# Two mixtures of experts in one kernel: rows turned on another engine, padding skipped, pairs of slabs reordered, weight transfers split

### What does this kernel compute?

```python
def hierarchical_moe(h, ...):          # block 1: 4 groups x 8 experts, 2 a token
    ...
    for g in range(N_GROUPS):
        a = jnp.einsum('nd,edf->nef', hf, w_gate[g])
        b = jnp.einsum('nd,edf->nef', hf, w_up[g])
        hid = jax.nn.silu(a) * b * gates[:, g, :, None].astype(hf.dtype)
        out = out + jnp.einsum('nef,efd->nd', hid, w_down[g])

def moe_ffn(h, ...):                   # block 2: 64 experts, 8 a token
    ...                                # gates from sigmoid scores, top 4 of 8 groups, top 8
    def expert_chunk(args):
        xc, gch = args
        hg = jnp.einsum('cd,edf->cef', xc, w_eg)
        hu = jnp.einsum('cd,edf->cef', xc, w_eu)
        a = jax.nn.silu(hg) * hu * gch[..., None]
        return jnp.einsum('cef,efd->cd', a, w_ed)
    routed = lax.map(expert_chunk, (tc, gc)).reshape(T, D)
    shared = (jax.nn.silu(t @ w_sg) * (t @ w_su)) @ w_sd
    return (routed + shared).reshape(B, S, D)
```

### What does the change do?

The rows of the second mixture are stored a second time in four parts (1 KB pieces), and an item's rows are gathered part by part, so that VectorE's 32 x 32 block transposes can turn them; only the first item is still turned on TensorE. The lists hold numbers out of bounds in empty places, and gathers and stores skip those; results are now stored by an indirect transfer of GpSimd with the filled rows alone. A pair computes gate/up, gate/up, down, down, with PSUM banks of its own for each slab. The gate lists are made behind the first pair, and the first quad's rows are fetched and turned there. Two lanes of the first quad's second gate/up half are loaded during the items, and the second quad's take their place. In all quads but one, the second half of the gate/up weights is loaded in two quarters, and both down products stand ahead of both sums.

```diff
...
+            def load_last_half(n, lanes, experts):
+                for part in range(2):
+                    c0 = 1024 * part
+                    for j in lanes:
+                        sp.dma_start(quad_w[:, 1, j, c0:c0 + 1024], A[f"w{n}_pack"][bass.ds(experts[j], 1), :, 2048 + c0:3072 + c0].rearrange("o p n -> p (o n)"))\
+                            .then_inc(E((f"moe{n}_quad_loaded1", f"moe{n}_quad_loaded_last")[part]), 16)
...
+                            load_item_down(0, experts[0])
                             sp.wait_ge(E("moe2_rows_fetched0"), 16)
                             sp.wait_ge(E("moe2_experts_listed"), 1)
-                        e = sp.value_load(item_expert[0:1, bass.ds(k, 1)], min_val=0, max_val=E2 - 1)
-                        sp.dma_start(item_gate_up(s).rearrange("p k n -> p (k n)"), A["w2_pack"][bass.ds(e, 1), :, 0:4096].rearrange("o p n -> p (o n)"))\
+                        experts.append(sp.value_load(item_expert[0:1, bass.ds(k, 1)], min_val=0, max_val=E2 - 1))
+                        sp.dma_start(item_gate_up(s).rearrange("p k n -> p (k n)"), A["w2_pack"][bass.ds(experts[s], 1), :, 0:4096].rearrange("o p n -> p (o n)"))\
                             .then_inc(E(f"moe2_gate_up_loaded{s}"), 16)
+                    for s in range(2):
                         if again:
-                            sp.wait_ge(E("moe2_down_made"), k)
-                        sp.dma_start(item_down(s).rearrange("p k f n -> p (k f n)"), A["w2_pack"][bass.ds(e, 1), :, 4096:6144].rearrange("o p n -> p (o n)"))\
-                            .then_inc(E(f"moe2_down_loaded{s}"), 16)
+                            sp.wait_ge(E("moe2_down_made"), i * 2 + s)
+                        if again or s == 1:
+                            load_item_down(s, experts[s])
+                def load_item_down(s, e):
+                    sp.dma_start(item_down(s).rearrange("p k f n -> p (k f n)"), A["w2_pack"][bass.ds(e, 1), :, 4096:6144].rearrange("o p n -> p (o n)"))\
+                        .then_inc(E(f"moe2_down_loaded{s}"), 16)
                 load_pair(0, False)
                 sp.wait_ge(E("bank_filled"), last_use("shdown"))
...
                         for half in (1, 0):
                             load_down(2, half, j, e)
-                with sp.Fori(1, pairs) as i:
+                load_pair(1, True)
+                sp.wait_ge(E("bank_filled"), group_at["gates2"][2])
+                sp.wait_ge(E("moe2_experts_listed"), 1)
+                sp.wait_ge(E("xn_parts_stored"), 16)
+                sp.wait_ge(E("moe2_experts_listed"), 1)
+                for j in range(2):
+                    e = sp.value_load(item_base[0:1, j:j + 1], min_val=0, max_val=E2 - 1)
+                    load_first_half(j, first_half[j], e)
+                with sp.Fori(2, pairs) as i:
                     load_pair(i, True)
                 return pairs
+            def load_first_half(j, dst, e):
...
+                first, second = quad_experts(0), quad_experts(1)
+                lane_after("moe2_gate_up_made", pairs * 2, 1, 0, second)
+                load_last_half(2, (1,), second)
+                sp.wait_ge(E("moe2_gate_up_made"), pairs * 2 + 1)
+                for j in (2, 3):
+                    load_first_half(j, quad_w[:, 1, j, :], first[j])
+                lane_after("moe2_down_made", pairs * 2, 2, 0, first)
+                lane_after("moe2_down_made", pairs * 2 + 1, 2, 1, first)
...
+            sp.wait_ge(E("xn_parted"), 2)
+            sp.dma_start(xn_parts_dram.rearrange("(t p a) n -> p t a n", p=P, a=4), xn_parts.rearrange("p t a k w -> p t a (k w)")).then_inc(E("xn_parts_stored"), 16)
...
+                def gather_parts(k, slot, count):
+                    pool.tensor_copy(part_now[:, slot, :], part_list[:, :, bass.ds(k, 1)].rearrange("p a o -> p (a o)")).then_inc(E(f"moe2_parts_taken{slot}"), 1)
+                    pool.wait_ge(E("moe2_parts_listed"), 1)
+                    pool.wait_ge(E(f"moe2_parts_taken{slot}"), count)
+                    pool.sem_inc(E("moe2_gathers_opened"), 1)
+                    for g in range(4):
+                        pool.indirect_dma_start(xg[:, slot, 256 * g:256 * (g + 1)], None, xn_parts_dram,
+                                                bass.IndirectOffsetOnAxis(ap=part_now[:, slot, g:g + 1], axis=0), bounds_check=4 * S - 1, oob_is_err=False)\
+                            .then_inc(E(f"moe2_rows_fetched{slot}"), 16)
+                def store(j, slot, copied_, count):
+                    pool.wait_ge(E("moe2_result_copied"), copied_)
+                    pool.sem_inc(E("moe2_stores_opened"), 1)
+                    pool.tensor_copy(row_now[:, slot:slot + 1], row_list[:, bass.ds(j, 1)]).then_inc(E(f"moe2_result_rows{slot}"), 1)
+                    pool.wait_ge(E("moe2_parts_listed"), 1)
+                    pool.wait_ge(E(f"moe2_result_rows{slot}"), count)
+                    pool.sem_inc(E("moe2_stores_opened"), 1)
+                    pool.indirect_dma_start(y_dram, bass.IndirectOffsetOnAxis(ap=row_now[:, slot:slot + 1], axis=0), ysb[:, slot, :], None,
+                                            bounds_check=WHOLE * P - 1, oob_is_err=False).then_inc(E(f"moe2_result_stored{slot}"), 16)
...
+                with pool.Fori(1, pairs) as i:
                     for s in range(2):
-                        j = i * 2 - 2 + s
-                        pool.wait_ge(E("moe2_rows_turned"), j + 1)
-                        pool.wait_ge(E("moe2_listed"), 1)
-                        gather(j + 1, 1 - s, f"tokens_taken{1 - s}", i)
+                        pool.wait_ge(E("moe2_rows_turned"), i * 2 + 1 + s)
+                        pool.wait_ge(E("moe2_parts_listed"), 1)
+                        gather_parts(i * 2 + 1 + s, 1 - s, i + 1)
+                    for s in range(2):
+                        store(i * 2 - 2 + s, s, i * 2 + s, i)
...
-                                            bass.IndirectOffsetOnAxis(ap=y_rows[:, t, k:k + 1], axis=0))\
+                                            bass.IndirectOffsetOnAxis(ap=y_rows[:, t, k:k + 1], axis=0), bounds_check=WHOLE * P - 1, oob_is_err=False)\
...
+            def quad_gather(n, q, taken, count):
+                pool.tensor_copy(token_now[:, 0:1], token_list[:, bass.ds(q, 1)]).then_inc(E(taken), 1)
+                pool.wait_ge(E(("moe1_tokens_listed", "moe2_quads_listed")[n - 1]), 1)
+                pool.wait_ge(E(taken), count)
+                pool.sem_inc(E(f"moe{n}_quad_gathers_opened"), 1)
+                pool.indirect_dma_start(xq, None, xn_dram[n], bass.IndirectOffsetOnAxis(ap=token_now[:, 0:1], axis=0), bounds_check=S - 1, oob_is_err=False)\
+                    .then_inc(E(f"moe{n}_quad_rows_fetched"), 16)
...
+                        elif g == 1 and n == 2 and first:
+                            pe.wait_ge(E("moe2_first_half_loaded"), 64)
+                        elif g == 1 and not first:
+                            pe.wait_ge(E(f"moe{n}_quad_loaded1"), i * 64 - 64)
                         else:
                             pe.wait_ge(E(f"moe{n}_quad_loaded{g}"), i * 64)
                         for k in range(4 * g, 4 * g + 4):
+                            if k == 6 and n == 1 and first:
+                                pe.wait_ge(E("moe1_quad_loaded_last"), 64)
+                            elif k == 6 and not first and not second:
+                                pe.wait_ge(E(f"moe{n}_quad_loaded_last"), i * 64 - 64)
...
                         mm.then_inc(E((f"moe{n}_quad_down_made", f"moe{n}_quad_down_half")[half]), 1)
+                    for half in (1, 0):
                         if half == 1:
                             pe.wait_ge(E(f"moe{n}_quad_half_copied"), i)
...
-                turn_rows(0, 16)
-                with pe.Fori(0, pairs) as i:
+                pe.wait_ge(E("moe2_rows_fetched0"), 16)
+                for k in range(KD):
+                    tr = nc.tensor.transpose(bank[:, 6 + k // 4, (k % 4) * P:(k % 4 + 1) * P], xg[:, 0, k * P:(k + 1) * P], ident[:])
+                tr.then_inc(E("moe2_rows_turned"), 1)
+                def pair_of(i):
                     for s in range(2):
                         j = i * 2 + s
...
                         pe.wait_ge(E(f"moe2_gate_up_loaded{s}"), i * 16 + 16)
                         for f in range(4):
                             for k in range(KD):
-                                mm = nc.tensor.matmul(bank[:, 2, f * P:(f + 1) * P], item_gate_up(s)[:, k, f * P:(f + 1) * P], xT[:, s, k, :],
+                                mm = nc.tensor.matmul(bank[:, 2 + s, f * P:(f + 1) * P], item_gate_up(s)[:, k, f * P:(f + 1) * P], xT[:, s, k, :],
                                                       start=(k == 0), stop=(k == KD - 1))
                         mm.then_inc(E("moe2_gate_up_made"), 1)
-                        turn_rows(1 - s, i * 16 + 16 * (s + 1))
-                        pe.wait_ge(E("moe2_hidden_made"), j + 1)
```

(106 more changed lines are left out.)

141 lines of the change are left out of this document (77 added, 64 removed).

### What does the profiler show before the change?

The page is one execution under the profiler, slowest core; times in us unless marked ns, Lnnn a source line. Parts: engine busy times, 40 slices in busy tenths (PEclk is TensorE's granted clock), DMA queues, the critical chain, the costliest instruction groups (busy, mean ns, idle before and its releaser), DMA issues.

```text
span 1224.0 us, 13832 instructions
## 1 busy us (share of the span) xinstructions
PE 1025.9 (84%) x5115; PEld 553.9 (45%) x5115; DVE 392.9 (32%) x887; ACT 204.5 (17%) x439; POOL 79.7 (7%) x129
## 2 busy tenths in 40 slices
PE   7999997876776666699999998899999999665566
PEld 3545543332221111245555444778787887321111
DVE  1795213143010000234914126322323223244412
ACT  2204202230111111202624021111111111000000
POOL 0000001101000000000000000110101001122000
PEclk9999998987898888899999997899999999977888
DMA  8551577898999999952598958799999999899996
GB/s 301 206 206 69 215 267 307 315 396 326 379 407 417 417 418 417 404 142 95 204 354 315 366 210 358 274 391 357 355 357 357 354 360 356 314 416 417 417 416 282
DMA packets 78509, 395.76 MB, mean 323 GB/s; under 512 B 17503, under 2 KB 19787, under 8 KB 53195
## 3 DMA queue, kind: packets, MB, share of 16 engines
q1 hardware_dynamic: 63803, 329.59, 69.5%
q0 software_dynamic: 11504, 54.19, 12.0%
q10 hardware_dynamic: 3168, 11.54, 2.3%
HBM read 347.05 MB, written 49.19 MB: 324 GB/s over the span
## 4 chain that ended last, share of the span: by engine, by line
PE 66%; DMA 23%; DVE 5%; ACT 2%; SPq 2%; issue 2%; DVEq 0%; POOL 0%; POOLq 0%
PE bank L805 29%; DMA wring<-in_w_pack 21%; PE bank L1047 13%; PE bank L1058 6%; PE bank L979 6%; PE bank L816 3%; PE bank L1083 2%; SPq L480 2%; PE bank L1001 1%; PE bank L870 1%; PE bank L1010 1%; DMA wring<-in_pack_z.0 1%; PE bank L837 1%; DVE PRT L2107 1%; ACT PRT L1420 1%
## 5 line engine op out<-in xcount | busy, mean ns | idle before, releaser
L805 PE MATMUL bank<-wring,hT 128*128 128x512 f32 (+3 forms) x608 | 251.6, 575 | 5.9 <-DVEq L1616 3.8
L979 PE MATMUL bank<-wring,kT 128*32 128x512 f32 x784 | 128.6, 809 | 86.1 <-DMA wring<-in_w_pack 82.0
L805 PEld LDWEIGHTS bank<-wring,hT 128*128 128x128 f32 x608 | 114.6, 201 | 133.9 <-issue 124.0
L1047 PEld LDWEIGHTS bank<-qT,wring 128*128 128x128 f32 x1408 | 164.2, 196 | 16.4 <-issue 12.7
L1047 PE MATMUL bank<-qT,wring 128*128 128x128 f32 x1408 | 164.7, 279 | 5.7 <-DMA wring<-in_w_pack 2.9
L979 PEld LDWEIGHTS bank<-wring,kT 128*32 128x32 f32 x784 | 29.8, 142 | 179.4 <-DMA wring<-in_w_pack 97.4
L1058 PE MATMUL bank<-wring,PRT 128*128 128x512 f32 x176 | 81.4, 606 | 1.3
L2107 DVE TENSOR_TENSOR PRT<-bank,PRT 128x256 f32<-128x256 f32 x22 | 9.3, 425 | 197.0 <-ACT PRT L1420 197.0
L805 PE MATMUL bank<-wring,yT 128*128 128x512 f32 x160 | 71.0, 597 | 0.7 <-ACT yT L1345 0.7
L1010 PE MATMUL bank<-yT 128*128 128x512 f32 x104 | 53.4, 637 | 19.6 <-ACT yT L1436 5.7
L1001 PE MATMUL bank<-wring,kiT 128*32 128x512 f32 x416 | 54.8, 649 | 10.8 <-ACT kiT L1431 5.7
(11 more groups left out here) (356 smaller groups left out, 982.2 us busy)
## 6 DMA issues: line engine op xcount, KB each, us to landing
wring<-in_w_pack SPq DMA_DIRECT2D x120, 1024.0 KB, 17.2
wring<-in_w_pack SPq DMA_DIRECT2D x104, 512.0 KB, 18.6
wring<-in_w_pack SPq DMA_DIRECT2D x22, 2048.0 KB, 9.0
y_dram<-gateB SPq DMA_DIRECT2D x8, 4096.0 KB, 19.5
wring<-in_w_ada POOLq DMA_DIRECT2D x24, 1024.0 KB, 7.3
y_dram<-PRT ACTq DMA_DIRECT2D x22, 512.0 KB, 9.1
wring<-in_pack_z.0 SPq DMA_DIRECT2D x1, 2048.0 KB, 10.8
wring<-in_pack_z.2 SPq DMA_DIRECT2D x1, 2048.0 KB, 18.7
```

The lines of the kernel that those rows point to most:

```text
L805: mm = nc.tensor.matmul(b[:, 0:n], lhs(k, t), w[:, k, c0:c0 + n], start=(k == 0), stop=(k == nk - 1))
L979: mm = nc.tensor.matmul(bank[lane[j], 0, :], xqT[:, k, lane[j]], w[:, (k % 4) * 512:(k % 4 + 1) * 512], start=(k == 0), stop=(k == KD - 1))
L1047: mm = nc.tensor.matmul(bank[:, 2, f * P:(f + 1) * P], item_gate_up(s)[:, k, f * P:(f + 1) * P], xT[:, s, k, :], start=(k == 0), stop=(k = ...
```

### How fast was the old version?

| | |
|---|---|
| median time | 1228.33 us |
| profiled execution: time, span | 1225.82 us, 1224.0 us |
| TensorE busy | 1025.9 us (84%) |
| VectorE busy | 392.9 us (32%) |
| ScalarE busy | 204.5 us (17%) |
| GpSimd busy | 79.7 us (7%) |
| mean granted clock | 0.922 |
| moved by DMA | 395.76 MB, mean 323 GB/s |
| chain that ended last | TensorE 66%, DMA 23%, VectorE 5% |

### Did it help?

Change in run time: -3.3%.

| | before | changed |
|---|---|---|
| median of the runs | 1228.37 us | 1187.49 us (1186.16 to 1188.94, 4 runs) |
| ratio, 95% interval | | 0.9674 (0.9652 to 0.9695) |
| profiled execution: time, span | 1225.82 us, 1224.0 us | 1188.94 us, 1187.1 us |
| first mixture: last addition to x starts at | 512.7 us | 513.7 us |
| whole slabs, first gate/up to end of last down | 785.8 to 1052.0: 266.2 us | 786.0 to 1030.1: 244.1 us |

So 22 us of the 37 us of span went in the whole slabs and 15 us in the stretch behind them, which is mostly the quads of the second mixture. The first mixture, which has the split transfers, the reordered sums and the skipped rows too, ended 1.0 us later.

A forecast was written before the change was run, and what follows sets the result against it. It took TensorE to bound the whole slabs, and transfers the first mixture and the four-expert groups behind the slabs. Savings of 20 + 12 + 4 = 36 us gave 1192 us, range 1174 to 1212.

The forecast's parts named there:

- TensorE paced the slabs and transfers would keep up: Whole slabs of the second mixture: TensorE sets the pace; a slab's weights, rows and results need 9 us at 416 GB/s.
- 0.92 us saved a slab: Whole slabs: transposes leave TensorE, silu and product hide behind it; a slab costs 7.16 + 3.70 = 10.86 us, from 11.78 us.
- 20 us for the stage: Whole slabs of the second mixture: 22 slabs, each 0.92 us shorter, save 20 us.
- 12 us in the quads: Four-expert groups behind the slabs, bound by weight traffic: earlier weights (5 us) and skipped rows (7 us) save 12 us.
- 7 us were forecast for it: Groups behind the slabs: 16 result gathers and 6 row gathers skip empty or foreign rows, 3.1 MB, saving 7 us.
- 5 us were forecast: Groups behind the slabs: two of the first group's weight transfers, 2.1 MB, come earlier, saving 5 us.
- 4 us in the first mixture from skipped rows: First mixture, bound by transfers: 512 routed rows gathered in at least 8 groups of 128; skipping saves about 4 us.
- matters only in the last group, under 1 us: Groups of four experts: quarters of weights and downs ahead of sums matter only in the last group, under 1 us together.
- The forecast of the other side, GpSimd as the limit: Whole slabs: GpSimd's issues or many 1 KB pieces make a slab 13 us, the time 1240 us; chance of slower 0.06.

### Why was the prediction right, and where it missed?

The main cause of the gain of 41 us: in the whole slabs (128 rows of one expert), which TensorE paces, the eight transposes of a slab and the wait for silu and product that they had filled went together. A slab fell from 11.78 to 10.58 us and the stage from 266.2 to 244.1 us, 22 of the 37 us that the profiled execution became shorter. With only the old order put back the kernel took 1210.24 us and the slab was again 11.78 us, with 0.93 us of idle TensorE in it; with the transposes put back in the new order it took 1204.57 us and the slab 11.45 us; with both, 1210.00 us and 11.78 us. So neither part is the gain alone: transposes that fill a wait cost nothing, and an order that removes the wait makes them cost their full 0.87 us.

- That TensorE paced the slabs and transfers would keep up: right. With all padding fetched and stored again a pair stayed at 21.16 us, with TensorE busy all the time, but the DMA share rose from 0.95 to 1.00. The skipped rows do not speed the slabs; they leave the transfers some room, and without it the stage took 1.6 us more.
- 0.92 us saved a slab, 10.86 us in all: too small, it was 1.20 us. The prediction had the eight transposes inside the 7.16 us of gate/up; they stood behind it, and 7.16 us stayed without them. What it took out, the wait for silu and product, is the 0.93 us of idle time that the old order alone shows. The other 0.27 us came with the order: two downs in a row took 6.87 us and one alone 3.70 us, as the first matmul behind a wait took 697 instead of 595 ns and nothing overlapped the last 0.16 us of gate/up before it. The Trainium skill, in "TensorE: Matmul & The Clock Gate", section "Step-by-step: what each phase is for", says that in a stream the drain of one matmul overlaps the fill of the next, while an isolated one cannot hide it; the 3.70 us against 3.43 us agree with that in sign.
- 20 us for the stage: 22 us, by two misses that nearly cancel. Eleven pairs at 2.40 us would be 26.4 us, but the gate lists and the turning of the first quad's rows now stand behind the first pair on TensorE, 4.4 us that the prediction did not count. The lists had stood ahead of the slabs, and that stretch became only 0.8 us shorter. The waits for weights and the lower clock at the start of the stage took about 7 us in both kernels.
- 12 us in the quads (four experts, 32 rows each) of the second mixture, which transfers pace: 15 us. With the padding back the stretch behind the slabs took 7.3 us more (7 us were forecast for it). Without the two lanes of weights loaded early it took 6.4 us more, 5.1 us of them until the last weights landed (5 us were forecast), though the slabs then took 4.4 us less. If these two add up, they are 13.7 of the 15.0 us. With the 2.2 us by which the stretch is shorter when the split is undone, 3.5 us remain. The order of downs ahead of sums and the first quad's turning moved ahead are in it, and were not tried alone.
- 4 us in the first mixture from skipped rows: wrong, its last addition moved from 512.7 to 513.7 us. The rows were indeed not moved, 1.15 instead of 2.62 MB between 340 and 500 us, and with the padding fetched again the last weights landed 1.4 us later. But the changed kernel lost 1.65 us to a lower clock behind them, and its end was no earlier (513.7 against 513.4 us). With the halves in one transfer and the rows skipped the last addition started at 509.6 us, 3.1 us earlier than in the kernel before; the order of downs ahead of sums is in that too.
- That splitting the second half of a quad's gate/up weights into quarters matters only in the last group, under 1 us: this is the step that failed. With the halves in one 1 MB transfer again, the kernel took 1178.86 us, a ratio of 0.9607 against 0.9674, 8 us less. While transfers pace a stage, the split into 512 KB goes with a rate of 413 instead of 417 GB/s in the first mixture, and of 412 to 414 instead of 415 to 417 GB/s in the quads of the second (1070 to 1150 us). The Trainium skill, in "DMA: Bandwidth & Descriptors", section "Bandwidth", has the rate rise with the size of a transfer, and asks for at least 1 MiB; these runs agree in direction, for many transfers in flight at once, by 1%. The split also halves the piece that a transfer writes into each partition, from 8 to 4 KB (15116 packets for 64.05 MB between 345 and 500 us against 12332 for 64.71 MB), and no run tells the two apart. In the profiled executions the difference is 6.5 us of span. 3.1 us of it are weights that land earlier, 2.4 us in the first mixture and 0.7 us in the second. Another 3.2 us are TensorE's clock in the last down and sums of the two mixtures, 1.65 and 1.5 us: behind waits of 3.14 and 2.99 us for weights the granted clock was 0.55 to 0.58 for 3 to 4 us, and with the halves in one transfer, behind 1.40 and 1.02 us, it stayed at 1.00. Whether the split makes that wait long is not shown: two of the six kernels with the split waited 1.50 and 1.87 us there in the first mixture, and ran at full clock.
- The forecast of the other side, GpSimd as the limit, did not come: five indirect transfers a slab took it to 21.65 of 40 us.

The time of 1187.49 us is 4.5 us under the forecast of 1192 us, inside its range. The sum was 36 us, and the profiled execution became 37 us shorter. That the two are so near is in part luck: the slabs and the quads gained 5 us more than forecast, and the first mixture lost 1 us where 4 us of gain were forecast.

### What carries over to other kernels?

Work that fills a wait is free, and moving it elsewhere gains only together with the change that removes the wait: look in the chain at what would stand there once the filler is gone. In a stage that TensorE paces, put independent products between a product and the one that needs its activation. In a stage that transfers pace, try a split of transfers, made so that the consumer may begin earlier, by itself: here it cost 8 us, in part by a lower rate in every group. And compare the clock of the last products before a change of 2 us is put down to the transfers.

### What did the runs show of the hardware?

- Two down products of eight matmuls in a row take 6.87 us, one behind a wait 3.70 us, at full granted clock; the first matmul behind the wait takes 697 ns, the first of the row 595 ns.
- The last down and sums of the first mixture, until the last addition, took 7.30 us behind a wait of 3.14 us, with a granted clock of 0.55 for 3 us, and 5.65 us behind a wait of 1.40 us, at 1.00.
- An indirect gather of 128 rows of 1 KB takes GpSimd 1.00 us to issue, one of 128 rows of 4 KB 0.96 us, so four parts cost four times as much; they land in 5.8 us each against 11.3 us (medians).
- A gather whose list has places out of bounds still shows the same number of packets (720 between 340 and 500 us) and moves only the bytes of the others, 1.15 instead of 2.62 MB.
- VectorE turned 128 x 1024 f32 in 32 x 32 blocks in 1.24 us while TensorE was busy all the time and the DMA share was 0.94.
- With DMA engines fully occupied, transfers of 512 KB (4 KB in each partition) against 1 MB (8 KB) for a third of the weights moved 413 against 417 GB/s.
